# A depthwise convolution on TensorE with half as many columns per product, placed between the FFN's up chunks

## The edit

U is kept as even and odd time steps (phase, tile, step). It is stored in DRAM once per block and comes back in 16 reads, one for each group of 16 channels and phase; each read takes 4 overlapping shifts of 16 rows. A product then covers 8 of the 32 taps for 16 channels and gives 32 output rows, 16 channels in two phases, over 256 steps. A tile has 32 products, as before, of 256 columns instead of 512. For blocks 2 to 7 a tile is computed behind each up chunk pair from the fourth on; block 1 is done in one piece behind the up products. The output of the norm and SiLU is brought back to channel order with 16 copies within SBUF.

```diff
+            def conv_tile(b, f, W):
+                key = ("dw", b, f)
+                if f == 0:
+                    if b == 0:
+                        pe.wait_ge(ur0_here, 256)
+                    else:
+                        pe.wait_ge(ur_here, 256 * b)
+                if f == 4 and b == 0:
+                    pe.wait_ge(ur0_here, 512)
+                bk = take(key)
+                for gg in range(2):
+                    for kq in range(4):
+                        for q in range(4):
+                            g = 2 * q + gg
+                            ins = pe.matmul(bk[32 * q:32 * q + 32, 256 * gg:256 * gg + 256], lhsT=W[:, (f % 2) * 32 + g * 4 + kq, :],
+                                            rhs=UR[:, f, g, 4 * kq:4 * kq + 256], start=kq == 0, stop=kq == 3)
...
-                    for kq in range(8):
-                        for g in range(4):
-                            ins = pe.matmul(bk[32 * g:32 * g + 32, :], lhsT=W[:, (f % 2) * 32 + g * 8 + kq, :],
-                                            rhs=UR[f // 4][:, f % 4, g, 4 * kq:4 * kq + 512], start=kq == 0, stop=kq == 7)
...
-                if b + 1 < nblk:
-                    conv(b + 1)
+                    if 1 <= b < nblk - 1 and jp >= 3:
+                        if jp % 2 == 1:
+                            Wc = chunk(b + 1, ("cw", (jp - 3) // 2), 64, ("dw", b + 1, jp - 2))
+                        conv_tile(b + 1, jp - 3, Wc)
+                if b == 0:
+                    conv(1)
...
+        def ur_from(g, ph, f0, n):
+            c0 = 272 * f0
+            return (RX[64 * ph:64 * ph + 64, 11264 + 2176 * g + c0:11264 + 2176 * g + c0 + n],
+                    bass.AP(ud_d.tensor, 16 * g * 4352 + 2176 * ph + c0, [[4352, 16], [1, 4], [1, n]]))
...
             def conv_out(b, f):
...
+                for gg in range(2):
+                    hs = slice(256 * gg, 256 * gg + 256)
+                    ins = act.activation(out=Y32[:, f, hs], in_=bank(key)[:, hs], func=AF.Identity, bias=pc("cdb", 2 * f + gg))
...
+                for gg in range(2):
+                    hs = slice(256 * gg, 256 * gg + 256)
+                    ins = act.activation(out=sq[:, hs], in_=bank(key)[:, hs], func=AF.Square, bias=pc("cdb", 2 * f + gg))
...
+                    if 1 <= b < nblk - 1 and j % 2 == 1 and j >= 7:
+                        conv_out(b + 1, (j - 7) // 2)
...
-                for k in range(16):
-                    g, tap = k // 4, k % 4
-                    pool.dma_start(out=UR[half][32 * tap:32 * tap + 32, :, g, :],
-                                   in_=U[32 * g:32 * g + 32, 4 * half:4 * half + 4, tap:tap + 540]).then_inc(ur0_here[half], 16)
...
+            h_first(0)
+            h_first(1)
             pool.wait_ge(halo_u, 1)
+            pool.wait_ge(cw_made, 4)
+            u_out(0)
+            pool.wait_ge(*cast_done(6))
+            u_in(0)
+            h_first(2)
+            u_out(1)
+            h_first(3)
+            u_in(1)
...
+            def u_store(b):
+                sp.wait_ge(halo_u, b + 1)
+                sp.wait_ge(*P.freed(("cv", b, 7)))
+                sp.dma_start(out=ud_d, in_=UM[:]).then_inc(u_gone, 16)
...
+                dst, src = ur_from(i // 2, i % 2, 0, 2172)
+                sp.dma_start(out=dst, in_=src).then_inc(ur_here, 16)
+
+            def conv_turn(b, i):
+                if i == 0:
+                    sp.wait_ge(c_silu, 8 * (b + 1))
+                q, gg, ph = i // 4, i // 2 % 2, i % 2
+                r0, r1 = 32 * q + 16 * gg, 32 * q + 16 * ph
+                sp.dma_start(out=BAF[r0:r0 + 16, 2048 * ph:2048 * ph + 2048],
+                             in_=XFS[r1:r1 + 16, 2048 + 2048 * gg:4096 + 2048 * gg]).then_inc(ba_here, 16)
...
-                if name[0] in ("ug", "uv") and name[1] >= 3 and b + 1 < nblk:
-                    k = 2 * (name[1] - 3) + (name[0] == "uv")
-                    for i in range(2 * k, 2 * k + 2):
-                        shift_copy(b + 1, i)
+                if name[0] in ("ug", "uv") and b + 1 < nblk:
+                    at = 2 * name[1] + (name[0] == "uv")
+                    if at == 4:
+                        u_store(b + 1)
+                    first_at, per = (10, 2) if b == 0 else (7, 4)
+                    if 0 <= at - first_at < 16 // per:
+                        for i in range(per * (at - first_at), per * (at - first_at) + per):
+                            shift_copy(b + 1, i)
```

More of the change, by code:

```diff
@@ L100, in _pcol @@
     PCOLS[name] = (sum(v[1] for v in PCOLS.values()), n)
-for _n, _w in [("bg", 16), ("cdw", 256), ("cdb", 8), ("clg", 8), ("clb", 8), ("bco", 8), ("gng", 16),
+for _n, _w in [("bg", 16), ("cdb", 16), ("clg", 16), ("clb", 16), ("bco", 8), ("gng", 16),
                ("fdw", 44 * 3), ("fdb", 44), ("zs", 8), ("epsx", 8), ("invf", 1), ("eps", 1), ("halfpi", 1)]:
@@ L110, in _vec, with _mixed, _conv_taps, _ident @@
     return np.ascontiguousarray(np.asarray(v, np.float32).reshape(-1, 128).T)
+def _mixed(v):
+    a = np.asarray(v, np.float32).reshape(8, 4, 2, 16).transpose(1, 3, 0, 2)
+    return np.stack([a, a], axis=1).reshape(128, 16)
+def _conv_taps(cw):
+    z = np.zeros((1, 1024), np.float32)
+    w = np.concatenate([z, cw, z])
+    j = np.array([0, 2, 4, 6, 1, 3, 5, 7])[:, None, None]
+    g = np.arange(4)[None, :, None]
+    p = np.arange(2)[None, None, :]
+    a = w[8 * g + j - p + 1].reshape(2, 4, 4, 2, 8, 8, 16)
+    return np.ascontiguousarray(a.transpose(0, 6, 1, 4, 5, 2, 3).reshape(128, 512))
+def _ident():
+    e = np.eye(128, dtype=np.float32)
+    ph = (np.arange(128) // 16) % 2
+    m = (ph[:, None] == ph[None, :]).astype(np.float32) / 1024
+    rows = ((np.arange(128) // 4 % 16)[:, None] == np.arange(16)[None, :]).astype(np.float32)
+    return np.ascontiguousarray(np.concatenate([e, m, rows], axis=1))
 def _consts():
@@ L145, in _pack_params @@
     put("bg", _vec(np.asarray(inp["b_gate"][0]).reshape(-1)))
[L146 to L151, removed]
+    put("cdb", _mixed(inp["conv_dw_b"][0]))
+    put("clg", _mixed(inp["conv_ln_g"][0]))
+    put("clb", _mixed(inp["conv_ln_b"][0]))
     put("bco", _vec(inp["b_conv_o"][0]))
@@ L260, in build_nc @@
         PS = [ps("PS%d" % i, [128, 512], F32) for i in range(8)]
[L262 to L265, removed]
+        IDB, ONB = IDT[:, 0:128], IDT[:, 128:256]
+        ID16 = IDT[:, 256:272]
+        RET, XFS = RX[:, 0:23296], RX[:, 23296:33536]
+        SBF = XFS[:, 0:2048].rearrange("p (s d e) -> p s d e", s=2, d=2)
+        XB = XFS[:, 2048:6144].rearrange("p (t c) -> p t c", t=4)
+        BAM = XFS[:, 2048:6144].rearrange("p (g f t) -> p f g t", g=2, f=8)
+        FC = XFS[:, 6144:10240].bitcast(F32).rearrange("p (s t) -> p s t", s=4)
+        BAF = BA[:].rearrange("p f t -> p (f t)")
+        BAV = BAF.rearrange("p (s f t) -> p f s t", s=2, f=8)
+        U = UM[:].rearrange("p (s f i) -> p f s i", s=2, f=8)
+        UA = UM[:].rearrange("p (a i) -> p a i", a=16)
         MIX = UM[:, 0:4096].rearrange("p (f t) -> p f t", f=8)
@@ L357, in build_nc @@
         cg_made, halo_u = sem("cg_tanh"), sem("halo_u")
-        ur0_here = [sem("ur0_here%d" % i) for i in range(2)]
-        ur_here = [sem("ur_here%d" % i) for i in range(2)]
+        u0_out, u_gone = sem("u0_out"), sem("u_gone")
+        ur0_here, ur_here, ba_here = sem("ur0_here"), sem("ur_here"), sem("conv_out_turned")
+        sq_used = sem("square_used")
         ys_made, qs_made = sem("conv_y_sum"), sem("conv_square_sum")
@@ L542, in conv_stats @@
                     pe.wait_ge(qs_made, b)
-                    for kind, X in (("m", YSB), ("e", QSB)):
+                    for kind, X in (("m", YSB if b == 1 else YSBU), ("e", QSB if b == 1 else QSBU)):
                         key = (kind, b)
                         bk = take(key)
-                        pe.matmul(bk[:], lhsT=ONB[:], rhs=X, start=True, stop=True).then_inc(P.full_sem(key), 1)
+                        for gg in range(2):
+                            ins = pe.matmul(bk[:, 0:256], lhsT=ONB, rhs=X[:, 256 * gg:256 * gg + 256], start=gg == 0, stop=gg == 1)
+                        ins.then_inc(P.full_sem(key), 1)
                     return
@@ L553, in conv_stats @@
                     for f in range(8):
-                        ins = pe.matmul(bk[:], lhsT=ONB[:], rhs=X[:, f, :], start=f == 0, stop=f == 7)
+                        for gg in range(2):
+                            ins = pe.matmul(bk[:, 0:256], lhsT=ONB, rhs=X[:, f, 256 * gg:256 * gg + 256], start=f + gg == 0, stop=f + gg == 8)
                     ins.then_inc(P.full_sem(key), 1)
@@ L851, in conv_out @@
                 act.wait_ge(*P.full(key))
-                if b > 0 and f == 0:
-                    act.wait_ge(f_hid, NJ * b)
-                act.activation(out=Y32[:, f, :], in_=bank(key)[:], func=AF.Identity, bias=pc("cdb", f)).then_inc(c_y, 1)
+                if b == 1 and f == 0:
+                    act.wait_ge(f_hid, NJ)
+                if b > 1 and f == 0 and b + 1 < nblk and not first(b + 1):
```

(101 more changed lines are left out.)

93 lines of the change are left out of this document (40 added, 53 removed).

## What the kernel has to compute

```python
z = h @ w_in                                   # 1024 -> 10240 columns
cv, cg, q, k, v, g, ga, gb = split(z)
u = cv * sigmoid(cg)                           # 1024 channels
u = causal_depthwise_conv(u, conv_dw_w, conv_dw_b)   # width 31
u = silu(layer_norm(u, conv_ln_g, conv_ln_b))
y_conv = u @ w_conv_o + b_conv_o
mix = sigmoid(ga + b0) * y_conv + sigmoid(gb + b1) * y_ret
h = layer_norm(alpha * h + mix @ w_out)
a = causal_depthwise_conv(h @ w_ffn_up, ffn_dw_w, ffn_dw_b)  # width 3
```

## Baseline

| | us |
|---|---|
| median of 3 runs | 3156.2 |
| lowest, highest | 3154.75, 3165.39 |
| the profiled execution | 3163.09 |
| its span, slowest core | 3161.5 |
| spans of the 8 cores | 3141.0 to 3161.5 |
| granted TensorE clock, all cores | 0.978 to 0.979 |

### One profiled run, no edit

One profiled execution on the slowest core, in us unless ns is written; L12 is line 12 of the kernel. 1 busy time (PEld: TensorE's weight loads), 2 busy tenths in 40 slices (PEclk: granted clock), 3 DMA queues, 4 the chain that ended last, 5 costly groups with the idle time before them and its releaser, 6 DMA issues.

```text
span 3161.5 us, 51362 instructions; the slowest of 8 cores (3141.0 to 3161.5 us)
## 1 busy us (share of the span) xinstructions
PE 2942.9 (93%) x15435; PEld 1362.1 (43%) x15710; DVE 1931.8 (61%) x3113; ACT 1352.4 (43%) x2045; POOL 1274.7 (40%) x1354
## 2 busy tenths in 40 slices
PE   4598777899999999999999999999999999999988
PEld 2244332344444444444444444444444444444433
DVE  4354655653777557764677637765576646774486
ACT  3585246543353425434263424534253433634151
POOL 6134113164343533365243633454332743434142
PEclk9799899999999999999999999999999999999989
DMA  8798898856665769577675767657694766656543
GB/s 274 275 331 295 312 295 301 288 185 207 184 180 174 222 199 208 178 216 193 202 208 158 217 215 198 185 177 198 208 218 165 217 209 183 188 181 166 193 125 139
DMA packets 270621, 669.29 MB, mean 212 GB/s; under 512 B 99984, under 2 KB 130704, under 8 KB 258192
## 3 DMA queue, kind: packets, MB, share of 16 engines
q1 hardware_dynamic: 232368, 535.16, 57.9%
q0 software_dynamic: 24304, 81.01, 7.9%
q10 hardware_dynamic: 13680, 49.81, 4.0%
HBM read 528.29 MB, written 85.46 MB: 194 GB/s over the span
## 4 chain that ended last, share of the span: by engine, by line
PE 75%; DMA 9%; DVE 4%; POOL 4%; issue 3%; ACT 3%; SPq 0%; ACTq 0%; DVEq 0%; POOLq 0%
PE PS L471 35%; PE PS L569 11%; PE PS L778 8%; PE PS L697 6%; DMA Y<-weights 3%; PE PS L712 3%; PE PS L738 3%; PE PS L535 3%; POOL T L1548 2%; DMA RET<-weights 1%; ACT WR L811 1%; PE PS L622 1%; DMA SF<-weights 1%; PE PS L603 1%; PE PS L618 1%
## 5 line engine op out<-in xcount | busy, mean ns | idle before, releaser
L471 PE MATMUL PS<-BA,WR 128*128 128x512 bf16 x3256 | 738.4, 383 | 48.5 <-DVE FR L1118 34.3
L471 PE MATMUL PS<-BB,WR 128*128 128x512 bf16 x3012 | 688.7, 381 | 25.3 <-ACT BB L831 8.4
L1118 DVE SCALAR_TENSOR_TENSOR FR<-PS,PAR,FR 128x511 f32<-128x511 f32 x704 | 508.0, 746 | 74.5 <-ACT ZHT L1072 35.8
L471 PEld LDWEIGHTS PS<-BA,WR 128*128 128x128 bf16 x3328 | 327.2, 99 | 449.4 <-issue 68.2
L471 PEld LDWEIGHTS PS<-BB,WR 128*128 128x128 bf16 x3072 | 299.3, 98 | 377.6 <-issue 30.2
L569 PE MATMUL PS<-WR,BB 128*128 128x512 bf16 x1997 | 448.3, 381 | 7.9 <-DVE XFS L1115 2.7
L1548 POOL TENSOR_TENSOR RET<-FR 128x512 bf16<-128x512 f32 x176 | 224.3, 1274 | 500.0 <-ACT FR L1059 500.0
L1069 ACT ACTIVATE FR<-PS,PAR 128x512 f32<-128x512 f32 x352 | 272.9, 779 | 243.3 <-PE PS L471 214.4
L1548 POOL TENSOR_TENSOR RET<-XFS 128x512 bf16<-128x512 f32 x128 | 160.2, 1272 | 436.7 <-DVE XFS L1115 435.4
L569 PEld LDWEIGHTS PS<-WR,BB 128*128 128x128 bf16 x2048 | 200.4, 98 | 249.6 <-issue 13.9
L778 PE MATMUL PS<-WR,RET 128*128 128x512 bf16 x1290 | 288.0, 382 | 10.7 <-ACT WR L811 8.5
(11 more groups left out here) (154 smaller groups left out, 3620.8 us busy)
## 6 DMA issues: line engine op xcount, KB each, us to landing
WR<-weights_bf SPq DMA_DIRECT2D x651, 512.0 KB, 4.8
weights_bf<-WR ACTq DMA_DIRECT2D x95, 512.0 KB, 10.5
Y<-weights SPq DMA_DIRECT2D x32, 1024.0 KB, 10.5
RET<-weights SPq DMA_DIRECT2D x29, 1024.0 KB, 12.1
h_kept<-T POOLq DMA_DIRECT2D x32, 512.0 KB, 3.7
T<-h_kept SPq DMA_DIRECT2D x32, 512.0 KB, 7.7
GV<-rowvecs POOLq DMA_DIRECT2D x31, 512.0 KB, 6.8
RET<-UM SPq DMA_DIRECT2D x112, 135.0 KB, 6.8
```

Of the source, the lines that this page charges most:

```text
L471: ins = pe.matmul(out, lhsT=W[:, kt, cols], rhs=X[:, kt, :], start=kt == 0, stop=kt == 7)
L1118: return dve.scalar_tensor_tensor(out=out, in0=in0, scalar=scalar, in1=in1, op0=op0, op1=op1)
```

## On the chip

The edit cost 2.8% of the run time.

The change makes the kernel slower: ratio of the times 1.0283, 95% interval 1.0262 to 1.0304. The changed kernel took 3245.8 and 3252.4 us; the one before took 3154.8 to 3165.4.

What follows compares the result with a forecast made beforehand. Behind block 1 it took TensorE as the bound, busy 79.42 of 80.30 us in an up stage. 3156 - 39 (shorter convolution) + 18 (waits for reads) = 3135 us, between 3106 and 3165; chances 0.70 faster, 0.15 within 0.3%, 0.15 slower.

Steps and rivals of the forecast that it cites:

- The convolution is paced by columns; half of them saves 6.5 us a block: Convolution of blocks 2 to 7: halved columns give up to 7.0 us, counted as 6.5 a block, 39 us in all.
- The reads make TensorE wait about 3 us a block: Up stage: 16 reads must land before the first convolution tile; about 3 us of wait a block, 18 us in all.
- The strongest way to the other side: Up stages: read burst holds back tiles and weights at 216 GB/s, 12 us a block, 3189 us; chance of slower 0.15.
- Nothing is lost by the wait itself: Up stages: the prediction counted only about 3 us of wait a block, with no term for a lower clock.
- The start was counted as zero: Blocks 0 and 1: nothing counted; fewer bytes per descriptor are wasted, but a store and its landing come in front.
- ScalarE and VectorE have room in the up stage: Up stage of 80.30 us: ScalarE, busy 47.06, takes 8 more pairs of short activations; VectorE is busy 64.74.

## Review

### Why the prediction was wrong

It forecast 3135 us and faster; the kernel became 2.8% slower. **The main cause is that the rearranged input, 4.4 MB a block, is asked for inside four weight chunks, which is more than the DMA engines move beside the weights before the first convolution tile needs it.** They ran full at 268 GB/s, and in each of six blocks TensorE stood still 10.7 us in the mean of the cores (11.9 on the slowest) and lost 2.0 us more to the lower clock. Four runs show it.

- With all reads issued at once the wait moved to the weight chunks, 10.3 us a block.
- The old kernel with its copies pushed together in the same place, and nothing else changed, went from 365.3 to 372.9 us a block.
- With the convolution behind the up products a block took 374.0 us with the reads in a burst, 4.9 us of it waits for weights, and 364.7 us with the reads spread over 16 chunks, when no product waited for input or for the up chunks' weights. (The run with 364.7 also has the old buffers for the squares, and takes block 0's input from SBUF.)

They also show what the place of the tiles adds: with the tiles between the up chunks the burst costs 10 us or more of waits a block, for input or for weights, and with the tiles last 4.9 us. No run spread the reads and left the tiles between the up chunks.

The prediction's steps, one by one:

- *The convolution is paced by columns; half of them saves 6.5 us a block.* The mechanism was right and the size nearly so. A tile takes 0.99 us, 31 ns a product where 54.4 ns were and 27 were hoped for; eight take 7.9 us instead of 13.93, a saving of 6.0 us. Within a tile the products start about 25 ns apart (32 of them span 1.06 us and one lasts 0.27 us), so the rest of the 31 ns is the handover between a tile and the up products. The Trainium skill, "TensorE: Matmul & The Clock Gate", section "Wait — 56ns, not 53.3ns?", puts the smallest distance between the starts of two matmuls at about 25 ns. The 25 ns within a tile agree with it.
- *The reads make TensorE wait about 3 us a block.* This step failed, and it is the largest miss. It divided 7 MB (the reads and five weight chunks) by 20.7 us, 335 GB/s, against a stage that had moved 216 GB/s; a wait of 3 us took some 295 GB/s for granted, which no row supported. Measured were 268 GB/s, and 8.8 MB instead of 7 between the first read and the last landing, because weights issued just before and behind the reads share the engines. 8.8 MB at 268 GB/s are 32.8 us; TensorE had work for 21.2 of them and waited the other 11.6 in the stage shown. At 268 GB/s the 7 MB alone would have made 5.4 us.
- *The strongest way to the other side is a wait of 12 us a block.* The mechanism is what happened, and it was given too little weight. That its number is close is partly luck: it came from 7 MB at 216 GB/s, both were too low, and the two errors nearly cancel. It left out the start and the lower clock, and its 3189 us are some 60 us short.
- *Nothing is lost by the wait itself.* This was left out, and it is wrong: TensorE comes back at the half clock, in the stage shown with a tile of 1.90 instead of 0.99 us and an up chunk pair of 8.85 instead of 7.01; in the mean it costs 2.0 us a block.
- *The start was counted as zero.* This failed too: 35.6 us up to the end of block 0, in the mean of the cores. A store has to land ahead of each half's reads, and the second took 22 us in full DMA queues. With block 0's copies taken from SBUF the first convolution ended 22 us earlier, and 25 us of the interval came back (591.1 to 565.9 us on the same four cores), though only 19.5 us of the mean span of all cores. Two other runs with block 0's copies from SBUF had 561.7 and 575.1 us, where the changed kernel had 589.3. A second part is the store of block 1's input: SyncE waits 20.4 us for that input while float32 weight loads stand behind it, and in the run without any store the loads went out unbroken and the interval was 5.7 us shorter still on the same four cores. SyncE's 16 copies of the convolution's output, which now stand between its weight loads, cost little: with block 0's copies from SBUF the loads behind them start 2 us later than before the change. What is left over the kernel before in the run without stores, 8 us, stays unexplained.
- *ScalarE and VectorE have room in the up stage.* Right: behind the reads' landing TensorE is busy 59.77 of 59.80 us, with the tiles among the up products. Behind the up products there is no such room. With the tiles there, TensorE waited for GpSimd's sums and ScalarE's banks, and a block was 0.6 us shorter than before the change, where the products alone had become at least 6 us shorter.

In the mean of the eight cores a block gains 6.0 us and loses 10.7 + 2.0, so 6.7 us are lost in the balance, and 6.7 were measured (365.3 to 372.0). The whole: 35.6 + 12.6 + 5 x 6.7 = 81.7 us, and the mean span of the eight cores went from 3150.0 to 3231.2. Against the forecast of 21 us gained that is a miss of 103 us: 46 from the wait, 36 from the start, 12 from the lower clock, 3 from the smaller saving. The other 6 us are lost in the interval with block 2's convolution, which took 12.6 us more than before; 3.7 us of its loss lie ahead of the up products, so they are not the convolution's, and their cause stays open.

### What to carry to other kernels

Before moving work earlier, divide the bytes that must now land ahead of it by the time that is left, and compare it with the rate that the trace shows with the DMA engines full. Count the weights too, and the transfers that are still in flight or queued behind and share the engines. A shortfall is a stall on TensorE, and here the order of the transfers only chose who waits. A saving on TensorE in a tail that other engines pace is not a saving, so the two halves of this change need each other: interleaved the tiles pay 6 us a block but want their input in a third of the time, behind the up products the input comes in time and the gain is gone. Half clock after an idle stretch adds about a fifth to its price here (2.0 on 10.7 us). A queue that waits for one thing holds back all that stands behind it: a store put into SyncE's stream of weight loads has to come when its data are ready.

### What the runs showed of the hardware

- Overlapping copies with 16 source rows and 4 shifts each, 271.5 KB, ran slower from SBUF than from DRAM: 167 against 268 GB/s with the engines 94% busy or more, 384.3 against 372.0 us a block. One issue of four such copies took SyncE 6.5 to 8.3 us, against 2.6 to 3.4 from DRAM:

```profile
1257.15 8.26 SPq L1893 DMA_DIRECT2D RX<-UM  x4
```

- Weight loads of 32 columns (97 ns in the records) and products of 256 columns, in turn over four column groups and the same rows, take 31 ns a pair when a tile of 32 stands between other products, and start about 25 ns apart within the tile; 256 in a row, with the tiles behind the up products, start 27 ns apart:

```profile
L564 PE MATMUL PS<-RX,WR x1792: 269/273/421, 550.5 to 2846.8; 128*32 128x256 bf16 x200
1305.01 1.06 PE L564 MATMUL PS<-RX,WR 128*32 128x256 bf16 x32
2073.37 7.24 PE L564 MATMUL PS<-RX,WR 128*32 128x256 bf16 x256
```

  The Trainium skill, "TensorE: Matmul & The Clock Gate", section "LDWEIGHTS (loading the stationary operand)", gives a load the time of its columns over 1.2 GHz, so by that page a load of 32 columns takes an estimated 27 ns. In its section "The mechanism" a load overlaps running products "only when row_grp differs", and a load into the background weight buffer is pulled ahead too. The row groups here are the same. A product's own share is about 27 ns, half of the 54.4 ns at 512 columns; with an estimated 27 ns for the load in front the pair would take 54 ns, and the trace has at most 31. So here loads and products of the same rows overlap, as the second of these would let them.
- Two activations of 256 columns took 0.84 us together where one of 512 took 0.69 to 0.78, so cutting one in two adds some 0.1 us each time.
